# Differential attention: all queries and keys first, all values last, and one chain of sixteen heads

### What is the reference?

```python
qkv = a @ w_qkv                                  # 1024 x 3072
q, k, v = jnp.split(qkv, [QK_WIDTH, 2 * QK_WIDTH], axis=-1)
q = q.reshape(B, S, N_HEADS, 2, HEAD_DIM_2)      # two score maps per head
k = k.reshape(B, S, N_HEADS, 2, HEAD_DIM_2)
v = v.reshape(B, S, N_HEADS, V_HEAD_DIM)
q = _partial_rotary(q, cos, sin)
k = _partial_rotary(k, cos, sin)
...
sc = jnp.einsum('bqhcd,bkhcd->bhcqk', qb, kb).astype(f32) * scale
sc = jnp.where(mask, sc, -jnp.inf)
pr = jax.nn.softmax(sc, axis=-1)
attn = (pr[:, :, 0] - lam * pr[:, :, 1]).astype(vb.dtype)
outs.append(jnp.einsum('bhqk,bkhe->bqhe', attn, vb))
...
o = _rmsnorm(o, subln_g, SUBLN_EPS) * (1.0 - lambda_init)
return o.reshape(B, S, V_WIDTH) @ w_o
```

### What was edited?

The values of both halves are projected last: `qkv` keeps the first half's keys and queries, and `qkv_rest` has the second half's keys and queries and then all values. The two generators of attention become one over sixteen pairs of tile and head, in which a weighing is issued once its difference is turned and its values are there, so that up to 13 turned differences are kept (5 before). While no values are there, a step of the attention is made at every second call. The queries and keys of the first half are turned after 4 - t units, t being the tile, as those of the second half were already.

```diff
--- before.py
+++ after.py
@@ -173,8 +173,8 @@
     s["gmlp_in"] = z[2:] + z[:2]
     s["gmlp_out"] = column_blocks(w["a_w_out_2"][0], D)
     q0, q1, k0, k1, v0, v1 = column_blocks(w["b_w_qkv_2"][0], 3 * D)
-    s["qkv"] = [k0, q0, v0]
-    s["qkv_rest"] = [k1, q1, v1]
+    s["qkv"] = [k0, q0]
+    s["qkv_rest"] = [k1, q1, v0, v1]
     s["attn_out"] = column_blocks(w["b_w_o_2"][0], D)
     for i in range(2):
         s["mlp_in", i] = column_blocks(w["f_w_up_2"][i], D_FF_2)
@@ -1554,7 +1554,7 @@
     q_t, k_t = rsb("q_t", [P, HEADS, SEQ]), rsb("k_t", [P, HEADS, SEQ])
     prob2 = Ring([rsb(f"prob2_{i}", [P, 2, SEQ]) for i in range(3)])
     diff = Ring([rsb(f"diff{i}", [P, SEQ]) for i in range(4)])
-    diff_t = Ring([rsb(f"diff_t{i}", [P, 2, P]) for i in range(5)])
+    diff_t = Ring([rsb(f"diff_t{i}", [P, 2, P]) for i in range(13)])
     rot = [rsb(f"rot{i}", [P, 2, 8, ROT // 2]) for i in range(4)]
     pos_i = rsb("positions", [P, 2], I32)
     lam_in = rsb("lambda_in", [P, 4, HD])
@@ -1617,7 +1617,7 @@
                             (v,), bank, freed)
                 turned_qk[i].append(item.on("act"))
 
-        defer(turn_it, 7 if i == 0 else 4 - t)
+        defer(turn_it, 4 - t)
 
     defer(lambda: loaded["p"](), 4)
     defer(set_up, 9)
@@ -1673,49 +1673,68 @@
         banks.give(bank, ("norm_heads_scaled", item.n + 1))
         normed[t, g] = item.on("dve")
 
-    def attend_diff(g):
-        while len(turned_qk[g]) < 4:
-            yield
-        heads = [(t, 4 * g + j) for t in TILES for j in range(4)]
+    def attend_diff():
+
+
+        heads = [(t, 4 * g + j) for g in range(2) for t in TILES for j in range(4)]
         scored, joined, turned, o_banks = {}, {}, {}, {}
-        for i in range(len(heads) + VALUE_LAG[g]):
-            if i >= VALUE_LAG[g]:
-                t, hd = heads[i - VALUE_LAG[g]]
-                while len(v_marks[g]) < t + 1:
-                    yield
-                if t not in o_banks:
-                    o_banks[t] = banks.take()
-                bank, freed = o_banks[t]
-                dt_, mark = turned.pop(i - VALUE_LAG[g])
-                j = hd - 4 * g
-                weighed = add("weigh", sums=[(bank[:, j * P:(j + 1) * P], dt_[:, k, :], vv[:, t - k, hd * P:(hd + 1) * P],
-                                              k == 0, k == t) for k in range(t + 1)],
-                              ready=(mark, *v_marks[g][:t + 1]), bank_freed=freed if j == 0 else ())
-                diff_t.give(dt_, weighed.on("pe"))
-                if j == 3:
-                    norm_heads(t, g, bank, weighed.on("pe"))
-                if (t, j) == (1, 1):
-                    turn_heads(0, g)
+        weighed = 0
+
+        def weigh_next():
+            t, hd = heads[weighed]
+            g, j = hd // 4, hd % 4
+            if j == 0:
+                o_banks[t, g] = banks.take()
+            bank, freed = o_banks[t, g]
+            dt_, mark = turned.pop(weighed)
+            item = add("weigh", sums=[(bank[:, j * P:(j + 1) * P], dt_[:, k, :], vv[:, t - k, hd * P:(hd + 1) * P],
+                                       k == 0, k == t) for k in range(t + 1)],
+                       ready=(mark, *v_marks[g][:t + 1]), bank_freed=freed if j == 0 else ())
+            diff_t.give(dt_, item.on("pe"))
+            if j == 3:
+                norm_heads(t, g, bank, item.on("pe"))
+            if (t, j) == (1, 1):
+                turn_heads(0, g)
+
+        def values_ready(behind):
+            return (weighed < len(heads) and weighed + behind in turned
+                    and len(v_marks[heads[weighed][1] // 4]) > heads[weighed][0])
+
+        for i in range(len(heads) + TURN_LAG):
+            g = min(i, len(heads) - 1) // 8
+            while len(turned_qk[g]) < 4:
+                yield
+            if values_ready(1):
+                weigh_next()
+                weighed += 1
             if 0 <= i - TURN_LAG < len(heads):
                 turned[i - TURN_LAG] = turn_diff(*joined.pop(i - TURN_LAG), heads[i - TURN_LAG][0])
             if i < len(heads):
                 scored[i] = diff_scores(*heads[i])
             if 0 <= i - 1 < len(heads):
                 joined[i - 1] = join(*scored.pop(i - 1), heads[i - 1][0])
-            if i < len(heads) + VALUE_LAG[g] - 1:
+            yield
+            if not v_marks[0]:
                 yield
+        while weighed < len(heads):
+            if values_ready(0):
+                if weighed == 12:
+                    turn_heads(1, 0)
+                weigh_next()
+                weighed += 1
+            yield
         for _ in range(2):
             yield
-        turn_heads(1, g)
+        turn_heads(1, 1)
 
     def turn_heads(t, g):
         to, c0, fresh = ((heads_t, 0, heads_fresh), (x_t, 4, ()))[g]
         item = turn_split(row[t][:, HALVES[g]], t, 4, to, c0, normed[t, g], fresh=fresh)
         row_free[t] = (item.on("pe"),)
 
-    TURN_LAG, VALUE_LAG = 4, (6, 8)
+    TURN_LAG = 4
     normed = {}
-    chores.extend(attend_diff(g) for g in range(2))
+    chores.append(attend_diff())
     one_later[0] = True
     products(stages["qkv_rest"], lambda b: (x_t, 0), qkv, lead=0, tail=0)
     flush()
```

### What does the profiler show before the change?

The page is one execution under the profiler, slowest core; times in us unless marked ns, Lnnn a source line. Parts: engine busy times, 40 slices in busy tenths (PEclk is TensorE's granted clock), DMA queues, the critical chain, the costliest instruction groups (busy, mean ns, idle before and its releaser), DMA issues.

```text
span 1262.3 us, 18701 instructions
## 1 busy us (share of the span) xinstructions
PE 1225.9 (97%) x7425; PEld 1057.3 (84%) x7425; DVE 786.5 (62%) x1242; ACT 655.7 (52%) x1025; POOL 94.3 (7%) x134
## 2 busy tenths in 40 slices
PE   7999999999999999999999999999999989999997
PEld 7999999576777899998788899887777678998885
DVE  6565655359767656655567766445776667665456
ACT  6454443536655545444565655444657646554434
POOL 3000000122100000000100000000204320000000
PEclk9999999899999999999999999999999999999999
DMA  8666456354335557557565656664654427656642
GB/s 242 187 217 186 156 181 179 104 153 119 109 120 188 160 159 248 171 166 227 164 199 167 217 200 192 192 185 154 195 183 149 134 87 230 200 175 200 189 151 88
DMA packets 112615, 218.52 MB, mean 173 GB/s; under 512 B 7314, under 2 KB 12450, under 8 KB 112400
## 3 DMA queue, kind: packets, MB, share of 16 engines
q1 hardware_dynamic: 111248, 214.62, 53.8%
q0 software_dynamic: 1280, 2.71, 1.2%
HBM read 216.22 MB, written 1.08 MB: 172 GB/s over the span
## 4 chain that ended last, share of the span: by engine, by line
PE 85%; DVE 7%; issue 3%; ACT 2%; POOL 1%; DMA 1%; DVEq 0%; POOLq 0%; SPq 0%; ACTq 0%
PE bank L1829 27%; PE bank L1831 26%; PE bank L1830 26%; PE bank L1840 3%; DVE weights_lo L2115 2%; PE bank L1919 1%; ACT weights_hi L1945 1%; DVE h L2184 1%; DVE row L2144 1%; PE bank L1912 1%; ACT squares L1964 0%; DVE weights_lo L2119 0%; DVE x_t_lo L2123 0%; DMA h<-in_x 0%; DMA weights_raw<-in_ple_w_proj 0%
## 5 line engine op out<-in xcount | busy, mean ns | idle before, releaser
L2115 DVE TENSOR_TENSOR weights_lo<-weights_raw,weights_hi 128x1024 fp32r<-128x1024 f32 (+1 forms) x366 | 431.3, 1194 | 281.0 <-ACT weights_hi L1945 280.0
L1945 ACT ACTIVATE weights_hi<-weights_raw 128x1024 fp32r<-128x1024 f32 (+1 forms) x396 | 403.1, 1033 | 306.2 <-PE bank L1831 271.3
L1829 PE MATMUL bank<-x_t_hi,weights_hi 128*128 128x256 f32 (+1 forms) x1088 | 309.8, 285 | 1.8 <-DVE weights_lo L2115 1.8
L1831 PE MATMUL bank<-x_t_hi,weights_lo 128*128 128x256 f32 (+1 forms) x1088 | 307.6, 283 | 0.0
L1830 PE MATMUL bank<-x_t_lo,weights_hi 128*128 128x256 f32 (+1 forms) x1088 | 307.1, 282 | 0.0
L1829 PE MATMUL bank<-weights_hi,x_t_hi 128*128 128x512 f32 (+2 forms) x568 | 230.7, 406 | 10.4 <-DVE weights_lo L2115 5.9
L1830 PE MATMUL bank<-weights_lo,x_t_hi 128*128 128x512 f32 (+2 forms) x568 | 222.0, 391 | 0.0
L1831 PE MATMUL bank<-weights_hi,x_t_lo 128*128 128x512 f32 (+2 forms) x568 | 221.4, 390 | 0.0
L1829 PEld LDWEIGHTS bank<-x_t_hi,weights_hi 128*128 128x128 f32 x1088 | 205.3, 189 | 2.7 <-DVE weights_lo L2115 2.2
L1830 PEld LDWEIGHTS bank<-x_t_lo,weights_hi 128*128 128x128 f32 x1088 | 205.7, 189 | 0.1
L1831 PEld LDWEIGHTS bank<-x_t_hi,weights_lo 128*128 128x128 f32 x1088 | 205.1, 189 | 0.0
(11 more groups left out here) (310 smaller groups left out, 1383.0 us busy)
## 6 DMA issues: line engine op xcount, KB each, us to landing
weights_raw<-in_ffn_w_in SPq DMA_DIRECT2D x80, 512.0 KB, 4.6
weights_raw<-in_f_w_up SPq DMA_DIRECT2D x64, 512.0 KB, 4.5
weights_raw<-in_f_w_down SPq DMA_DIRECT2D x64, 512.0 KB, 4.7
weights_raw<-in_ffn_w_out SPq DMA_DIRECT2D x44, 512.0 KB, 4.6
weights_raw<-in_w_in SPq DMA_DIRECT2D x32, 512.0 KB, 3.7
weights_raw<-in_b_w_qkv SPq DMA_DIRECT2D x24, 512.0 KB, 4.7
weights_raw<-in_a_w_in SPq DMA_DIRECT2D x16, 512.0 KB, 4.9
weights_raw<-in_ple_w_gate SPq DMA_DIRECT2D x16, 512.0 KB, 4.6
```

The costliest lines, as they stand in the source:

```text
L1829: pe.matmul(it.to, sh, mh, start=it.first and i == 0, stop=False)
L1831: last = pe.matmul(it.to, sl, mh, start=False, stop=it.last and end)
L1945: act.activation(it.hi, it.source, ACT.Copy).then_inc(signal["split.act"], 1)
L2115: dve.tensor_tensor(it.lo, it.source, it.hi.bitcast(F32), ALU.subtract).then_inc(signal["split.dve"], 1)
```

### How long did it take before?

| what | value |
|---|---|
| time, median of 3 | 1263.19 us |
| the profiled execution's time / its span | 1264.04 us / 1262.3 us |
| TensorE matmul busy | 1225.9 us, 97% of the span |
| VectorE / ScalarE / GpSimd busy | 786.5 (62%) / 655.7 (52%) / 94.3 us (7%) |
| share of TensorE in the chain that ended last | 85% |
| copy of a finished product out of its bank (L1995), median | 0.674 us |
| end of the last weighing to the turn of its normalised heads | 1023.61 to 1027.83 us: 4.2 us |

### What was predicted before the run?

TensorE, 97% busy, was taken to bound the kernel, so its standing still counts. Costs of 10.8 us less gains of 4.9 us gave +5.9 us, 1269; it predicted 1268.5 us, range 1262 to 1274.

### Did it help?

Slower: a run takes 0.87% more time than it did.

| what | before | after |
|---|---|---|
| time, median | 1263.02 us (1260.66 to 1264.89, 4 runs) | 1275.17 us (1272.50 to 1278.70, 4 runs) |
| ratio after / before, 95% interval | | 1.0087 [1.0071, 1.0103] |
| profiled execution / span | 1264.04 / 1262.3 us | 1274.92 / 1273.2 us |
| TensorE busy | 1225.9 us (97%) | 1226.8 us (96%) |

The first product of the `qkv` stage starts at 913.61 us before and 913.41 after. The wait for the low part of the next stage's input, the one of 0.67 us, ends at 1041.15 before and at 1052.06 after. That is 127.5 against 138.7 us, 11.1 more, and from there to the end of the span both take 221.2 us. So the whole difference between the two profiled executions, 10.9 us, lies between these two points. The medians differ by 12.1 us; the ratio with its interval stands for 9 to 13 us.

What follows compares the result with a forecast made beforehand.

Steps and rivals of the forecast that it cites:

- the rotated rows come no earlier: Turn of the first half's queries: TensorE stands 4.75 us for tile 0 and 1.6 for tile 1, 5.8 us more.
- The wait for tile 1: Turn of the first half's queries, tile 1: TensorE stands 1.6 us for the rotated rows.
- lifted keys: First half's scores, following the turn at once: an added wait like the second half's 1.15 us one.
- What held the rows back: First half's rotation: ScalarE's and VectorE's queue behind the rotary tables, issued in the same order as before.
- the first half's tile 1 is turned five weighings later: Turn of the first half's tile 1 heads: its 1.44 us wait should go.
- another turn of heads: Turn of the second half's tile 0, soon after its norm with a 4.2 us chain: about 2 us cost.
- may come on top: TensorE's low clock after so long a wait: 0.90 over 35 us before, 3.5 us, kept outside the sum.
- The gains: Attention to output projection: the 2.82, 1.44 and 0.6 us waits should go, about 4.9 us in all.
- The 2.82 us wait for the last heads: Last normalised heads, turned three products after their last weighing: this 2.82 us wait should go.
- The 0.6 us wait for a difference: TensorE's wait for a difference in the attention: counted as a gain of 0.6 us.
- the copy of their values: Two weighings issued right behind the value product whose 0.67 us copy they read: about 0.9 us each.
- The forecast's 5.9 us: Sum over the attention and its projections: 10.8 us of costs less 4.9 us of gains, +5.9 us, giving 1269.

Runs made afterwards that it cites:

- the kernel with both edits: Changed kernel with first half's queries and keys turned after 7 units again and its tile 1 heads one weighing earlier: 1266.96 us, ratio 1.0018.

### Why was the prediction wrong in its size?

The forecast was slower by 5.3 us, 1268.5 us with a range of 1262 to 1274. It came out 12.1 us slower, 1275.17 us against 1263.02 (ratio 1.0087, interval 1.0071 to 1.0103). The direction and the first cause were right; the sum left out two terms, a wait at the first reader of the turned heads and the fall of TensorE's clock.

**Main cause.** TensorE, which bounds this stretch, was made to wait twice for work of other engines that was not finished, and each time its clock fell to half. The first wait is the turn of the first half's queries and keys, issued two products behind the last query product instead of five or six: 4.77 and 0.50 us idle, and 16 transposes in 3.93 us instead of 2.18. The second is the second product of the output projection, which reads heads turned just ahead of it: 3.94 us idle. With the turn's delay put back and those heads turned one weighing earlier, the kernel took 1266.96 us, ratio 1.0018 (1.0000 to 1.0036), though the values were still last and the sixteen heads one chain. So some 8 of the 12 us are these two waits with their clock. The early turn alone, put into the kernel before, cost some 6 us (1269.93 against 1264.25 us, ratio 1.0049).

Point by point:

- **That the rotated rows come no earlier, so that their turn waits 5.8 us more.** Right but for its size: 4.77 + 0.50 - 0.58 = 4.7 us. The wait for tile 1 was forecast at 1.6 us; it is 0.50, because the transposes of tile 0 ran at half clock and took up the rest. The first scores wait 0.99 us for their lifted keys (turned by TensorE, then copied by ScalarE), but the like wait of the second half fell from 1.15 to 0.83 us, so 0.7 us more where 1.15 was forecast. The rotations ended as late as before, 945.63 and 948.10 us, while TensorE arrived at 940.92.
- **What held the rows back** was named as ScalarE's and VectorE's queue behind the rotary tables. Undoing that delay was not enough. With the tables set up four units earlier these were done 5.7 us sooner, yet the queries' copy came 1.9 us later and the time did not fall (ratio 1.0089). ScalarE works in order, and the copies stand behind weight splits, which then waited 1.32 and 1.49 us for their loads. That ScalarE, VectorE and GpSimd take their work strictly in order is also what the Trainium skill says (Perfetto Trace Analysis, Per-engine timelines); the traces here agree: the copy started right as the split ahead of it ended. Whether any other order would have the rows ready two products on was not tried.
- **That the first half's tile 1 is turned five weighings later, which saves its 1.44 us wait.** This is the step that failed, with the clock below. It looked at when the turn's own input would be ready, not at who reads its output. The output projection's second product reads these heads, and at that point the program issues steps of the attention one behind the other until they are turned. So the norm of the second half's tile 0 was issued ahead of the turn, and VectorE did the five steps of that norm (1021.33 to 1024.83 us, 1.12 us of it waiting for GpSimd) before the low part of the heads. Turning them one weighing earlier, ahead of that norm, cut the wait from 3.94 to 1.28 us. The forecast's 2 us for another turn of heads, the second half's tile 0, did not come: that turn had no wait.
- **The clock, told as something that "may come on top", at 3.5 us.** It belonged in the sum, which it would have brought to some 1272.6 us. In the wait of 4.77 us the granted clock fell from 1.00 to 0.50, the lower of the two levels (1.2 and 2.4 GHz), and came back at 950 us; in the wait of 3.94 us it fell too and came back at 1028.5. The cost is 3.93 - 2.18 = 1.7 us for the transposes and 2.72 - 1.39 = 1.3 us for the product behind the second wait, 3 us together. The Trainium skill has the same two levels for an idle and a busy TensorE (TensorE: Matmul & The Clock Gate, Part 1), and the trace agrees: 512-column matmuls started every 0.43 us at half clock and every 0.23 us at full clock.
- **The gains.** The 2.82 us wait for the last heads went, as forecast, and so did the 1.44 us wait and one of 1.18 us. The 0.6 us wait for a difference did not go: it became 1.69 us, and scores waited 1.41 us for a bank that a norm still held. Two weighings waited 0.78 us each for the copy of their values (0.9 forecast).

Sum of the waits after 940 us: 15.7 us after the change, 7.8 before, so +7.9; with 3 us for the clock that is 10.9, against 11.1 us by which the stretch grew. (Ahead of 940 us the two are about even: the kernel before had half clock from 914 to 920.6 us, and after the change TensorE waited 1.8 us longer for weights there.) The forecast's 5.9 us lacked 1.9 us of the product's wait (3.9 in place of 2), the 1.4 and 1.1 us of banks and differences with the 0.6 that was booked as a gain, and the 3 us of clock; against that, 3.0 us of its terms were too high or gains that it missed (1.1 at the turn, 0.5 at the lifted keys, 0.2 at the weighings, 1.2 at the wait of 1.18 us).

What stays open: the kernel with both edits is still some 2 us over the kernel before (its interval begins at no difference). In its profiled execution the stretch is 3.4 us longer: the waits after 940 us are 9.0 us in total against 7.8, and behind a wait of 1.95 us for lifted keys the clock fell, so that the scores took 0.73 us in place of 0.42 and the product behind them 2.67 in place of 1.39, 1.6 us together. Whether the late values cost anything beyond that was not tested.

### What carries over to other kernels?

Where the bounding engine works in order, moving work earlier in its program buys nothing until its operands are ready: read from the trace when they are finished and when the engine will arrive, for every moved instruction and also for the first reader of its result. An operand that is split or normalised on the way is as late as the last piece of work queued ahead of it on those engines. And price a wait of several microseconds on TensorE with the half clock that may follow it (here 3 us beside 7.9 us of waits), not by its length alone.

### What did the runs show of the hardware?

How long the clock stays at half after a like wait differs between executions. Behind the same wait of 4.7 to 4.8 us the granted clock was at 0.50 from about 943.2 to 950 us after the change and from about 940.6 to 954 us with the heads turned earlier; the part of the stretch that holds this took 2.7 us longer there.

The length of the wait does not tell either whether the clock falls. In the one profiled execution of the kernel before it fell behind a wait of 2.78 us (to 0.50, from 914 to 920.6 us) and stayed at 1.00 behind one of 2.82 us. Behind the 2.45 us wait at the first product of the stretch it stayed at 1.00 after the change, and fell in the kernel with both edits (0.50 over 914 to 916 us), whose program is the same up to there. That kernel's clock also fell behind a wait of 1.95 us.

The clock also moves times far from an edit. Ahead of the stretch the program is the same in all kernels that have the new order. That part took 913.4 us in the profiled execution after the change, where the granted clock was 0.98 between 200 and 300 us, and 910.6 and 910.5 us with the turn's delay put back and with the heads turned earlier, where it was 1.00. Among the four runs after the change, the one with the lowest mean clock (0.986) took 1278.70 us and the one with the highest (0.995) 1272.50 us. So a stretch of a trace tells more of an edit worth 3 us than single times do: with the heads turned earlier the second part of the stretch was 3 us shorter, while the median time (1274.43 against 1275.17 us) hardly shows it. What the runs without a kept trace lost is not known.
